# The last slice of h in an expert block, turned in the middle of the down products of the slice before it

### Which function is being tuned?

```python
def swiglu(h, w1, w3, w2):
    return (jax.nn.silu(h @ w1) * (h @ w3)) @ w2

def moe_swiglu(h, router, w1, w3, w2):
    ...
    xb = h_ext[slot_tok].reshape(n_blocks, MOE_BLOCK, D)     # 128 rows of 1024

    def expert_block(args):
        xblk, e = args
        return swiglu(xblk, w1[e], w3[e], w2[e])             # w1, w3: 1024x3584; w2: 3584x1024

    yb = lax.map(expert_block, (xb, block_expert)).reshape(P, D)
    ...
```

### Which lines change?

The transposes of the last slice (slice 6) move from behind `down(5)` to its middle, behind its second unit of four. On ScalarE and VectorE the split of the transposed tile moves forward in their order by one unit of weights, ahead of the unit that belongs to the last step of `down(5)`.

```diff
 # TensorE
                 def down(s):
                     pe.wait_ge(heT_ready, n * NS + s + 1)
                     for j in range(JC):
+                        if s == NS - 2 and j == JC // 2:
+                            turn_h(NS - 1)
                         down_part(s, j, 0)
                         down_part(s, j, 1).then_inc(unit_done if j < JC - 1 else down_done, 1)
...
                     if s > 0:
                         down(s - 1)
-                turn_h(NS - 1)
                 if type(n) is not int or n < NBLK - 1:
                     turn_x(n + 1)
                 down_last()
 # ScalarE
                         if kind == "w3" and u == 0 and s > 0:
                             turn(s - 1)
+                        if (kind, s) == ("w2", NS - 2) and u == 2:
+                            turn(NS - 1)
...
                     if (kind, s) == ("w2", NS - 2):
-                        turn(NS - 1)
                         high(BLOCK_UNITS - 1)
 # VectorE
                         if kind == "w3" and u == 0 and s > 0:
                             turn(s - 1)
+                        if (kind, s) == ("w2", NS - 2) and u == 2:
+                            turn(NS - 1)
                         m += 1
...
                     if (kind, s) == ("w2", NS - 2):
-                        turn(NS - 1)
                         low(BLOCK_UNITS - 1)
```

### What did one profiled run look like?

One profiled execution on the slowest core, in us unless ns is written; L12 is line 12 of the kernel. 1 busy time (PEld: TensorE's weight loads), 2 busy tenths in 40 slices (PEclk: granted clock), 3 DMA queues, 4 the chain that ended last, 5 costly groups with the idle time before them and its releaser, 6 DMA issues.

```text
span 1595.2 us, 24714 instructions
## 1 busy us (share of the span) xinstructions
PE 1541.8 (97%) x8723; PEld 1336.9 (84%) x8723; DVE 1251.6 (78%) x1455; ACT 1081.7 (68%) x1387; POOL 124.9 (8%) x111
## 2 busy tenths in 40 slices
PE   9999999999999999999999999999999999999993
PEld 8888899999988878887887887887887887887883
DVE  4588655554457757998998999999999998999995
ACT  5366554443447646887887887887787887787884
POOL 0015000000003501001001001001001001002001
PEclk9999999999999999999999999999999999999997
DMA  7531335355333179999999999999999999999961
GB/s 280 207 117 54 104 117 199 111 199 197 139 126 115 45 283 343 385 371 352 390 378 361 390 371 363 388 372 362 391 378 355 391 370 356 394 387 350 396 250 64
DMA packets 193213, 446.69 MB, mean 280 GB/s; under 512 B 7559, under 2 KB 9892, under 8 KB 193140
## 3 DMA queue, kind: packets, MB, share of 16 engines
q1 hardware_dynamic: 187616, 430.01, 73.5%
q0 software_dynamic: 5056, 15.31, 2.7%
q10 hardware_dynamic: 468, 0.40, 0.1%
HBM read 438.98 MB, written 8.81 MB: 281 GB/s over the span
## 4 chain that ended last, share of the span: by engine, by line
PE 87%; DVE 6%; ACT 3%; issue 2%; DMA 1%; POOL 0%; DVEq 0%; SPq 0%; POOLq 0%; ACTq 0%
PE bank L746 80%; PE bank L1078 2%; PE bank L843 1%; DVE w_lo L462 1%; PE bank L871 1%; DMA ring<-in_w_in_dram 1%; ACT w_hi L1424 1%; DVE w_lo L1800 1%; DVE tiles L1635 0%; PE bank L734 0%; DVE tiles L1519 0%; PE bank L818 0%; PE bank L718 0%; PE bank L703 0%; DVE expert_hT_lo L1892 0%
## 5 line engine op out<-in xcount | busy, mean ns | idle before, releaser
L1800 DVE TENSOR_TENSOR w_lo<-ring,w_hi 128x1024 fp32r<-128x1024 f32 x675 | 810.6, 1223 | 85.0 <-ACT w_hi L1424 54.9
L1424 ACT CAST w_hi<-ring 128x1024 fp32r<-128x1024 f32 x675 | 708.6, 1055 | 156.2 <-PE bank L746 155.5
L746 PE MATMUL bank<-w_hi,xg_hi 128*128 128x512 f32 x896 | 355.2, 396 | 3.5 <-DVE w_lo L1800 2.6
L746 PE MATMUL bank<-w_lo,xg_hi 128*128 128x512 f32 x896 | 349.5, 390 | 0.0
L746 PE MATMUL bank<-w_hi,xg_lo 128*128 128x512 f32 x896 | 349.0, 390 | 0.0
L462 DVE TENSOR_TENSOR w_lo<-ring,w_hi 128x1024 fp32r<-128x1024 f32 x138 | 175.3, 1273 | 141.1 <-ACT w_hi L455 141.0
L746 PE MATMUL bank<-x_hi,w_hi 128*128 128x272 f32 x864 | 253.9, 294 | 7.5 <-ACT vtok L1206 4.5
L746 PE MATMUL bank<-x_lo,w_hi 128*128 128x272 f32 x864 | 249.8, 289 | 0.0
L746 PE MATMUL bank<-x_hi,w_lo 128*128 128x272 f32 x864 | 249.4, 289 | 0.0
L746 PEld LDWEIGHTS bank<-w_hi,xg_hi 128*128 128x128 f32 x896 | 168.3, 188 | 42.8 <-DVE w_lo L1800 9.0
L746 PEld LDWEIGHTS bank<-w_lo,xg_hi 128*128 128x128 f32 x896 | 168.1, 188 | 35.9
(11 more groups left out here) (269 smaller groups left out, 1411.5 us busy)
## 6 DMA issues: line engine op xcount, KB each, us to landing
ring<-in_moe_w_dram SPq DMA_DIRECT2D x338, 1024.0 KB, 7.4
ring<-in_w_in_dram SPq DMA_DIRECT2D x14, 2048.0 KB, 8.5
ring<-in_dense_w_dram SPq DMA_DIRECT2D x14, 2048.0 KB, 7.9
ring<-in_w_out_dram SPq DMA_DIRECT2D x4, 2048.0 KB, 7.8
y_rows<-expert_y POOLq DMA_DIRECT2D x16, 256.0 KB, 3.8
ring<-in_dense_w_dram SPq DMA_DIRECT2D x2, 1536.0 KB, 7.0
ring<-in_dense_w_dram SPq DMA_DIRECT2D x2, 1024.0 KB, 5.4
y_rows<-tiles POOLq DMA_DIRECT2D x3, 512.0 KB, 9.6
```

The lines of the kernel that those rows point to most:

```text
L746: i = pe.matmul(out, *((w, x) if w_first else (x, w)), start=start and k == 0 and p == 0, stop=stop and k == len(pairs) - 1 and p == 2)
L1424: act.copy(WH[:, (len(UNITS) + m) % NW, :], src).then_inc(hi_ready, 1)
L1800: dve.tensor_tensor(WL[:, i, :], src, WH[:, i, :].bitcast(F32), ALU.subtract).then_inc(lo_ready, 1)
```

### What were the times without the change?

| | before |
|---|---|
| time, median of 3 (lowest to highest) | 1603.06 us (1599.80 to 1605.39) |
| the profiled execution: time / span | 1597.02 us / 1595.2 us |
| TensorE (PE) busy | 1541.8 us, 97% |
| VectorE (DVE) busy | 1251.6 us, 78% |
| ScalarE (ACT) busy | 1081.7 us, 68% |
| chain that ended last: PE | 87% |

### Did it help?

Faster: a run takes 0.58% less time than it did.

| | before | after |
|---|---|---|
| time, median of 9 (lowest to highest) | 1601.88 us (1599.57 to 1605.39) | 1591.53 us (1587.76 to 1598.55) |
| ratio, 95% interval | | 0.9942 (0.9922 to 0.9962) |
| the profiled execution: time / span | 1597.02 / 1595.2 us | 1598.55 / 1596.8 us |
| mean granted clock of that execution | 0.990 | 0.985 |

The kernel became faster by 10.4 us in this comparison, which is outside the range given. The profiled execution of after is the longest of its nine, and even longer than that of before, so the spans alone mislead, and the two traces have to be compared stage by stage.

What follows compares the result with a forecast made beforehand. The prediction took TensorE as the bound in the expert blocks. A gain of 0.6 to 0.8 us in each of 8 blocks, about 6 us in all, gave 1597.0 us, with a range of 1594.5 to 1600.5.

Steps and rivals of the forecast that it cites:

- The bound and the wait: Expert blocks: TensorE is the bound, and the w2 products' wait for the late split, 4.9 us in 8 blocks, is lost.
- The sum inside a block: End of each expert block: slice 6's products start at 1083.1 instead of 1083.89, less about 0.05, gaining 0.6 to 0.8 us.
- one more change to transposes and back: TensorE in each expert block: an extra switch from products to transposes and back, costing about 0.05 us.
- eight transposes at 0.86 us: TensorE at a block's end: four transposes take 0.43 us start to start, so eight take about 0.86.
- Where VectorE would do its part: VectorE's split behind the third of four weight units, about 1081.6 to 1082.3 instead of 1083.06 to 1083.75.
- The way to the slower side: VectorE nearly full: slice 6's products wait for the last two weight units, some 0.6 us more per block, about 1608 us.
- The time itself: Whole kernel: 1597.0 us, range 1594.5 to 1600.5; chance of faster by over 0.3% 0.67, within 0.3% 0.28, slower 0.05.

### Why was the prediction right or wrong?

**The main cause.** The change makes an expert block 0.8 us shorter, because the last slice is handed from engine to engine earlier. Before, its transposes on TensorE ended at 1082.41 us in the block examined, ScalarE's half of the split ran from 1082.44 to 1083.03, VectorE's from 1083.06, and the products that need both started at 1083.89, 0.86 us later than they could. With the transposes in the middle of the products before them, and one unit of weights fewer ahead of the split on ScalarE and VectorE, the tile is ready 0.9 us before it is needed, and TensorE's wait for it (4.9 us of recorded idle time in 8 blocks) is gone. Seven periods of a block went from 843.6 to 837.9 us, in the traces of two executions of each kernel within 0.1 us. At equal granted clock the changed kernel is 6.4 us faster (standard error 0.2, over 85 runs of the two kernels). Moving only the transposes on TensorE made the kernel 2.0 us slower than before, moving them and ScalarE's half 1.7 us slower, moving them and VectorE's half 1.9 us faster; of the combinations run, only all three together give the 6.4. Moving the two halves without the transposes was not run; by the trace of before they would have had nothing to work on earlier.

**The bound and the wait: right.** The prediction took TensorE as the bound in the expert blocks and the late split as a full loss. The wait disappeared, and no new one came in its place; the next block's start moved along with its old wait of 0.37 us.

**The sum inside a block: right.** It said that products of slice 6 would start 0.8 us earlier, less 0.05 for one more change to transposes and back, and called that 0.6 to 0.8 us a block, about 6 us in all. The trace shows 0.86 less 0.06. It took eight transposes at 0.86 us, twice the 0.43 of four, and they measure 0.79; that is the 0.07 by which the start comes earlier than forecast. The recorded idle time of 0.61 us a block would have been too small a price: a matmul's record runs on behind the moment at which the next could start (0.39 us recorded, 0.23 from start to start), so the wait has to be taken from start to start (1.65 us from the transposes of x to the next product before, 0.79 after).

**Where VectorE would do its part: right.** It was expected behind the third of four units and about 0.8 us before the products are due; it came 0.9 us before. The prediction gave no time to ScalarE's half, which has to come first: it was over at 1085.89, 0.7 us before VectorE took it up at 1086.58. The way to the slower side, that weights split behind the turn would come too late, didn't happen in the change. It did in a small way with ScalarE's part left in its old place: there the last unit's products stopped a little for their `w_lo`, and the gain was 1.9 us where 3 were expected.

**The time itself: wrong.** The prediction was 1597.0 us with 1594.5 as its low end, and the measured median was 1591.53. The step that failed is the base of the sum and the width around it: 6 us were taken from a median of three runs, 1603.06 us, as if a run's time were settled to within a few microseconds. It isn't. Runs of one and the same kernel differ by 11 us (1587.55 us at a mean granted clock of 0.992, 1598.55 at 0.985), and over all runs a clock lower by 0.001 goes with 1.39 us more. Over 64 runs the kernel before has a median of 1600.2, 2.9 under the base that was used; over 21 the changed one has 1594.9, just inside the range. The gain itself was sized well, 6 us against 6.4. The miss of 5.5 us (1597.0 against 1591.5) adds up so: the base was 2.9 too high, the nine executions have a median 3.4 us under that of all 21, and 0.8 goes the other way, as the medians of all runs differ by 5.3 us and 6.1 were taken off. The nine runs that gave the 10.4 us had a median clock of 0.990 for the changed kernel; the clocks of the nine of before weren't noted, but their median of 1601.88 is where the line has a clock of about 0.987. Those 0.003 would be 4 us, which with the 6.4 makes the 10.4. This last step is worked out, not shown. When the changed kernel was run again, 12 times beside 29 of before, with median clocks of 0.988 and 0.989, the gap was 4.9 us (ratio 0.9968), which is 6.4 less about 1.4. That the nine runs fell so low was luck as far as the record shows, and neither the prediction nor its range had a term for it.

Whether the change has any influence on the clock was tested only by counting: over 21 runs the changed kernel's mean clock has a median of 0.988, over 64 that of before 0.988 as well.

### What carries over to other kernels?

When a tile is handed over several engines, find what each step waited for before you move one of them: here VectorE's half waited for ScalarE's, and ScalarE's for the transposes. Where an engine runs in program order, moving the first step alone uncovers the next limit: with only the transposes moved, 0.68 us of VectorE's work stood behind a unit of weights that nobody needed yet, and the result was a loss. Move the tile on all its engines, and check what comes behind it on each. Read such a wait from start to start, in a periodic stage by its period in the trace, and compare whole times only at equal granted clock if the effect is under one per cent.

### What did the runs show of the hardware?

The granted clock differs from one execution of a kernel to the next in stretches with no difference in the program. In the first 60 us one execution of the changed kernel shows 0.93, 0.81 and 0.91, another 1.00 in all three; from 180 to 200 us 0.91 against 1.00. In the routing ahead of the expert blocks both dip, one to 0.55 from 600 to 610 us, the other to 0.83 from 590 to 600. The code is the same in both, so the change can't have made the 10.3 us between them before the end of the first block; 7.4 lie ahead of the routing and 2.9 in it, where the clocks differ. The seven periods behind agree within 0.1 us. The Trainium skill, "TensorE: Matmul & The Clock Gate" (part 1, the HAM clock gate), describes two levels, 1.2 and 2.4 GHz, and says that the number of matmuls at the low one differs from run to run of the same kernel. The two traces agree: from 18 to 26 us one has 0.50 in every stretch of 2 us, the other 1.00, and the first fits 119 matmuls into the 20 us from 20 to 40, the other 143. The same section puts the cost of the ramp, the time at the low level before the clock rises, at under 1% of a typical span. What the runs here show is not that cost as a whole but how much executions differ: from the clock of 0.985 to that of 0.993 it is 11 us, 0.7%, and that is more than the whole change.
